# Opening on one head and a quarter of the first tile, with the second tile's load behind them

## What was changed

Head 0's weights of tile 0 now come with the small vectors as the first load, and the weights of heads 1 and 2 as another behind the second half of tile 0. The first half of tile 0 comes as two loads of 256 tokens. SyncE asks for tile 1 and what follows only when head 0's weights and the first 256 tokens have landed. The warm-up has 12 products instead of 17. Head 0's weights are rounded by VectorE; head 0 is multiplied in pieces of 256, 256 and 512 tokens, and heads 1 and 2 after it. The small operations on `lbl` and ScalarE's Exp and Sqrt move behind tiles 1 and 2.

```diff
+WARM = 12
+OPENING = ((0, 256), (256, 512), (512, 1024))
...
+        head_raw, small, rest_raw = F_own[:, 0:P], F_own[:, P:P + SMALL], F_own[:, P + SMALL:FCOLS + SMALL]
...
-            sp.dma_start(F_own[:, 0:FCOLS + KT + 2 * HEADS], w_first0).then_inc(first_loaded[0], 16)
+            sp.dma_start(F_own[:, 0:P + SMALL], w_first0[:, 0:P + SMALL]).then_inc(head_loaded, 16)
             sp.dma_start(X[0][:, HALF:T], x_t[0][:, HALF:T]).then_inc(x_loaded[0], 16)
+            sp.dma_start(rest_raw, w_first0[:, P + SMALL:FCOLS + SMALL]).then_inc(first_loaded[0], 16)
+            sp.wait_ge(head_loaded, 16)
+            sp.wait_ge(x_quarter_loaded[0], 16)
             for k in range(1, KT):
                 sp.dma_start(X[k], x_t[k]).then_inc(x_loaded[k], 16)
                 sp.dma_start(w_raw[:, first_cols(k)], w_first[:, first_cols(k)]).then_inc(first_loaded[k], 16)
...
-            act.dma_start(X[0][:, 0:HALF], x_t[0][:, 0:HALF]).then_inc(x_half_loaded, 16)
+            for q in range(2):
+                cols = slice(*OPENING[q])
+                act.dma_start(X[0][:, cols], x_t[0][:, cols]).then_inc(x_quarter_loaded[q], 16)
             act.wait_ge(const_ready, 2)
             act.activation(frms[:, 0:1], zero[:, 0:1], ACT.Exp).then_inc(warm_done, 1)
+            act.wait_ge(head_loaded, 16)
+            for part in range(len(OPENING)):
+                high_x(0, part)
             first_high(0)
-            high_x(0, 0)
-            high_x(0, 1)
-            act.wait_ge(lb_step, 3)
-            act.activation(lbl, lbl, ACT.Exp).then_inc(lb_exp, 1)
-            act.wait_ge(warm_done, 1)
-            act.activation(frms[:, 0:1], eps[:, 0:1], ACT.Sqrt).then_inc(warm_done, 1)
             for k in range(1, KT):
                 high_x(k)
                 first_high(k)
                 square_x(k - 1)
+                if k == 2:
+                    act.wait_ge(lb_step, 3)
+                    act.activation(lbl, lbl, ACT.Exp).then_inc(lb_exp, 1)
+                    act.wait_ge(warm_done, 1)
+                    act.activation(frms[:, 0:1], eps[:, 0:1], ACT.Sqrt).then_inc(warm_done, 1)
...
-            dve.wait_ge(first_loaded[0], 16)
-            dve.tensor_tensor(lbm[:], lbl[:, 0, :], lbl[:, 1, :], ALU.max).then_inc(lb_step, 1)
...
-            low_x(0, 0)
-            low_x(0, 1)
+            dve.wait_ge(head_loaded, 16)
+            dve.tensor_copy(v_hi[:, 0:P], head_raw).then_inc(head_hi, 1)
+            dve.wait_ge(head_hi, 1)
+            dve.tensor_tensor(v_lo[:, 0:P], head_raw, v_hi[:, 0:P].bitcast(f32), ALU.subtract).then_inc(head_lo, 1)
+            for part in range(len(OPENING)):
+                low_x(0, part)
             first_low(0)
...
+            def opening_products():
+
+                pe.wait_ge(head_hi, 1)
+                for part in range(len(OPENING)):
+                    cols = slice(*OPENING[part])
+                    pe.wait_ge(xhi_ready, part + 1)
+                    pe.matmul(F_BANK[0][:, cols], v_hi[:, 0:P], h_hi[:, 0, cols], start=part != 1, stop=False, skip_group_check=True)
+                    pe.wait_ge(head_lo, 1)
+                    pe.matmul(F_BANK[0][:, cols], v_lo[:, 0:P], h_hi[:, 0, cols], start=False, stop=False, skip_group_check=True)
+                    pe.wait_ge(xlo_ready, part + 1)
+                    pe.matmul(F_BANK[0][:, cols], v_hi[:, 0:P], h_lo[:, 0, cols], start=False, stop=False, skip_group_check=True)
+                for i, (w, h) in enumerate(((v_hi, h_hi), (v_hi, h_lo), (v_lo, h_hi))):
+                    pe.wait_ge(flo_ready if i == 2 else fhi_ready, 1)
+                    for half in range(2):
+                        cols = slice(half * HALF, (half + 1) * HALF)
+                        for head in range(1, FIRST):
+                            mm = pe.matmul(F_BANK[head][:, cols], w[:, head * P:(head + 1) * P], h[:, 0, cols],
+                                           start=i == 0, stop=False, skip_group_check=True)
+                return mm
...
-            keep_warm(17)
-            for k in range(KT - 1):
+            keep_warm(WARM)
+            opening_products().then_inc(a_done, 1)
+            for k in range(1, KT - 1):
                 first_products(k, (0, 1, 2)).then_inc(a_done, 1)
```

More of the change, by code:

```diff
@@ L190, in build_program @@
         K, G, AT, og = (region[:, i * D:(i + 1) * D] for i in range(4))
-        first_raw, small = F_own[:, 0:FCOLS], F_own[:, FCOLS:FCOLS + KT + 2 * HEADS]
+        SMALL = KT + 2 * HEADS
+        head_raw, small, rest_raw = F_own[:, 0:P], F_own[:, P:P + SMALL], F_own[:, P + SMALL:FCOLS + SMALL]
         g1 = small[:, 0:KT]
@@ L216, in build_program @@
         x_loaded = [sem(f"x_loaded{k}") for k in range(KT)]
-        x_half_loaded = sem("x_half_loaded")
+        x_quarter_loaded = [sem(f"x_quarter_loaded{q}") for q in range(2)]
+        head_loaded = sem("head_loaded")
         first_loaded = [sem(f"first_loaded{k}") for k in range(KT)]
@@ L227, in build_program @@
         xhi_ready, xlo_ready, sq_ready, acc_ready = sem("xhi_ready"), sem("xlo_ready"), sem("sq_ready"), sem("acc_ready")
+        head_hi, head_lo = sem("head_hi"), sem("head_lo")
         fhi_ready, flo_ready, a_done = sem("fhi_ready"), sem("flo_ready"), sem("a_done")
@@ L283, in prepared @@
         def prepared(k):
-            return k + 2
+            return k + len(OPENING)
         TOT = {1: F_own[:]}
@@ L379, in high_x @@
             def high_x(k, part=None):
-                cols = slice(0, T) if part is None else slice(part * HALF, (part + 1) * HALF)
-                act.wait_ge(x_half_loaded if part == 0 else x_loaded[k], 16)
+                cols = slice(0, T) if part is None else slice(*OPENING[part])
+                act.wait_ge(x_quarter_loaded[part] if part in (0, 1) else x_loaded[k], 16)
                 act.activation(h_hi[:, k, cols], X[k][:, cols], ACT.Copy, scale=g1[:, k:k + 1]).then_inc(xhi_ready, 1)
@@ L390, in first_high @@
                 act.wait_ge(first_loaded[k], 16)
-                act.activation(v_hi[:, first_cols(k)], w_raw[:, first_cols(k)] if k else first_raw, ACT.Copy).then_inc(fhi_ready, 1)
+                if k:
+                    act.activation(v_hi[:, first_cols(k)], w_raw[:, first_cols(k)], ACT.Copy).then_inc(fhi_ready, 1)
+                else:
+                    act.activation(v_hi[:, P:FCOLS], rest_raw, ACT.Copy).then_inc(fhi_ready, 1)
             def split(unit):
@@ L609, in first_low @@
                 dve.wait_ge(fhi_ready, k + 1)
-                dve.tensor_tensor(v_lo[:, first_cols(k)], w_raw[:, first_cols(k)] if k else first_raw, v_hi[:, first_cols(k)].bitcast(f32),
-                                  ALU.subtract).then_inc(flo_ready, 1)
+                if k:
+                    dve.tensor_tensor(v_lo[:, first_cols(k)], w_raw[:, first_cols(k)], v_hi[:, first_cols(k)].bitcast(f32),
+                                      ALU.subtract).then_inc(flo_ready, 1)
+                else:
+                    dve.tensor_tensor(v_lo[:, P:FCOLS], rest_raw, v_hi[:, P:FCOLS].bitcast(f32), ALU.subtract).then_inc(flo_ready, 1)
             def split(unit):
@@ L619, in _ @@
             dve.memset(ones, 1.0).then_inc(ones_ready, 1)
-            dve.wait_ge(first_loaded[0], 16)
-            dve.tensor_tensor(lbm[:], lbl[:, 0, :], lbl[:, 1, :], ALU.max).then_inc(lb_step, 1)
-            dve.wait_ge(lb_step, 1)
-            for r in range(2):
-                dve.tensor_tensor(lbl[:, r, :], lbl[:, r, :], lbm[:], ALU.subtract).then_inc(lb_step, 1)
-            low_x(0, 0)
-            low_x(0, 1)
+            dve.wait_ge(head_loaded, 16)
[4 more added lines that the diff above has]
+                low_x(0, part)
             first_low(0)
@@ L630, in _ @@
                 first_low(k)
+                if k == 1:
+                    dve.tensor_tensor(lbm[:], lbl[:, 0, :], lbl[:, 1, :], ALU.max).then_inc(lb_step, 1)
+                    dve.wait_ge(lb_step, 1)
+                    for r in range(2):
+                        dve.tensor_tensor(lbl[:, r, :], lbl[:, r, :], lbm[:], ALU.subtract).then_inc(lb_step, 1)
                 if k > 1:
@@ L945, in first_products @@
                         cols = slice(half * HALF, (half + 1) * HALF)
-                        if i < 2 and (half == 0 or k == 0):
-                            pe.wait_ge(xlo_ready if i else xhi_ready, prepared(k) if k else half + 1)
+                        if i < 2 and half == 0:
+                            pe.wait_ge(xlo_ready if i else xhi_ready, prepared(k))
                         for head in range(FIRST):
                             mm = pe.matmul(F_BANK[head][:, cols], w[:, k * FCOLS + head * P:k * FCOLS + (head + 1) * P], h[:, k, cols],
-                                           start=(k == 0 and i == 0), stop=(k == KT - 1 and i == 2), skip_group_check=True)
+                                           start=False, stop=(k == KT - 1 and i == 2), skip_group_check=True)
                 return mm
@@ L1258 @@
```

(2 more changed lines are left out.)

## The program it belongs to

```python
def hybrid_layer(x, norm_g, w_in, pool_w, pool_scale, lb, rec_norm_g, w_out):
    h = rmsnorm(x, norm_g)
    proj = jnp.einsum('btd,de->bte', h, w_in)            # 1024 -> 6144
    # pool_in, pool_gate, q, f_logit, i_in, rec_gate are slices of proj
    y_pool = causal_multiscale_pool(pool_in, pool_w, pool_scale) * jax.nn.silu(pool_gate)
    f = lb + (1.0 - lb) * jax.nn.sigmoid(f_logit)
    rec = hgrn2_chunked(heads(jax.nn.silu(q)), heads(1.0 - f), heads(i_in), heads(jnp.log(f)))
    # per-head rmsnorm of rec, times rec_norm_g
    y_rec = rec * jax.nn.silu(rec_gate)
    return x + jnp.einsum('bte,ed->btd', jnp.concatenate([y_pool, y_rec], -1), w_out)
# and a final rmsnorm; x is (1, 1024, 1024), 8 heads of 128
```

## The kernel as it stood

| what | value |
|---|---|
| median of 3 executions | 292.96 us |
| the profiled execution's own time | 292.91 us |
| its span on the slowest core | 291.1 us |
| TensorE matmuls busy | 282.6 us, 97% |
| VectorE, ScalarE busy | 198.0 us (68%), 138.3 us (48%) |
| first warm-up product | 1.05 us |
| TensorE idle before the first real product | 1.8 us |

### Profiler output for the unedited kernel

How to read it: one execution, slowest core, us unless ns; L and a number is a source line. 1 busy time by engine, 2 the same in 40 slices (tenths; PEclk the granted TensorE clock), 3 DMA queues, 4 the chain that set the end, 5 groups by cost and what they waited for, 6 DMA issues and landing times.

```text
span 291.1 us, 4140 instructions; the slowest of 8 cores (288.6 to 291.1 us)
## 1 busy us (share of the span) xinstructions
PE 282.6 (97%) x1666; PEld 239.3 (82%) x1666; DVE 198.0 (68%) x234; ACT 138.3 (48%) x170; POOL 1.5 (1%) x8
## 2 busy tenths in 40 slices
PE   8899999999999999999999999999999999999992
PEld 7688888888888889888898888888888888888881
DVE  0599869996997583567653685779766875443692
ACT  2999366222344356263464523244552743324672
POOL 0000000000000000000100000000000000000000
PEclk9999999999999999999999999999999999999997
DMA  6994355242005742635646423144065152993001
GB/s 129 320 328 173 144 154 157 72 144 75 0 0 216 218 135 82 218 106 182 217 138 225 133 86 122 64 143 179 12 207 215 34 188 93 347 334 93 2 0 72
DMA packets 13986, 41.90 MB, mean 144 GB/s; under 512 B 1552, under 2 KB 4368, under 8 KB 13968
## 3 DMA queue, kind: packets, MB, share of 16 engines
q1 hardware_dynamic: 13680, 41.12, 44.0%
q10 hardware_dynamic: 288, 0.52, 0.9%
HBM read 41.11 MB, written 0.52 MB: 143 GB/s over the span
## 4 chain that ended last, share of the span: by engine, by line
PE 95%; DMA 2%; ACT 1%; DVE 0%; issue 0%
PE BW L1016 30%; PE BZ L994 11%; PE BZ L1038 8%; PE BX L1085 8%; PE BY L1113 4%; PE BX L1051 4%; PE BX L949 4%; PE BX L994 4%; PE BW L949 4%; PE BW L994 4%; PE BX L1038 4%; PE BY L949 4%; DMA F_own<-w_first 2%; PE BY L1103 2%; PE BX L1065 1%; PE BY L1134 1%
## 5 line engine op out<-in xcount | busy, mean ns | idle before, releaser
L616 DVE TENSOR_TENSOR w_lo<-w_raw,w_hi 128x1024 fp32r<-128x1024 f32 x51 | 61.7, 1222 | 48.1 <-ACT w_hi L406 47.3
L406 ACT ACTIVATE w_hi<-w_raw 128x1024 fp32r<-128x1024 f32 x51 | 53.6, 1058 | 38.2 <-DMA w_raw<-w_units 12.9
L1016 PE MATMUL BW<-v_hi,h_hi 128*128 128x512 f32 x128 | 51.7, 404 | 0.0
L1016 PE MATMUL BW<-v_lo,h_hi 128*128 128x512 f32 x128 | 49.9, 390 | 0.0
L1016 PE MATMUL BW<-v_hi,h_lo 128*128 128x512 f32 x128 | 49.9, 390 | 0.0
L1016 PEld LDWEIGHTS BW<-v_lo,h_hi 128*128 128x128 f32 x128 | 24.0, 188 | 5.2
L459 ACT ACTIVATE v_pre<-BW,rin 128x512 f32<-128x512 f32 x14 | 9.6, 688 | 38.8 <-PE BW L1016 38.8
L1016 PEld LDWEIGHTS BW<-v_hi,h_hi 128*128 128x128 f32 x128 | 24.1, 188 | 4.6
L1016 PEld LDWEIGHTS BW<-v_hi,h_lo 128*128 128x128 f32 x128 | 24.1, 188 | 4.3
L440 ACT ACTIVATE FS<-FS 128x1024 f32<-128x1024 f32 x8 | 8.5, 1061 | 19.6 <-DVE FS L667 19.5
L677 DVE TENSOR_TENSOR_SCAN FS<-FS,zero 128x896 f32<-128x896 f32 x8 | 16.2, 2019 | 0.3
(11 more groups left out here) (211 smaller groups left out, 529.6 us busy)
## 6 DMA issues: line engine op xcount, KB each, us to landing
w_raw<-w_units SPq DMA_DIRECT2D x59, 512.0 KB, 4.6
rinB<-gains SPq DMA_DIRECT2D x3, 512.0 KB, 4.6
kT<-w_units SPq DMA_DIRECT2D x3, 512.0 KB, 7.1
w_raw<-w_first SPq DMA_DIRECT2D x7, 192.0 KB, 10.2
kT<-x_t SPq DMA_DIRECT2D x2, 512.0 KB, 8.5
v_own<-x_t SPq DMA_DIRECT2D x1, 512.0 KB, 10.3
S<-x_t SPq DMA_DIRECT2D x1, 512.0 KB, 10.0
Q<-x_t SPq DMA_DIRECT2D x1, 512.0 KB, 10.5
```

The costliest lines, as they stand in the source:

```text
L406: act.activation(like_raw(split_target(unit, w_hi, v_hi), n), raw(n), ACT.Copy).then_inc(hi_ready, 1)
L616: dve.tensor_tensor(like_raw(split_target(unit, w_lo, v_lo), n), raw(n), like_raw(split_target(unit, w_hi, v_hi), n).bitcast(f32), ALU.sub ...
L1016: mm = pe.matmul(BW[:, t % 2 * HALF:(t % 2 + 1) * HALF], x[:, k, tile], w[:, cols], start=(k == 0 and i == 0), stop=(k == KT - 1 and i == ...
```

## On the chip

New time over old: 1.0026, so close to no change.

The changed kernel takes 293.44 us in the median. Against the kernel before, run beside it, the ratio is 1.0026 with a 95% interval of 1.0016 to 1.0037: 0.26% slower, some 0.76 us, within the 2% that counts as a difference, but clear of the noise. The forecast was 291.9 us.

The account below looks back on a forecast made before the run. The prediction took TensorE, busy for 97% of the span, to bound the kernel. From 292.96 us it subtracted 1.2 gained at tile 1 and added 0.1 lost at the norm: 291.9 us, range 290.7 to 293.8.

Parts of the forecast that it names:

- The opening pieces land near 5.4 us and products start near 6.1: Opening: first data shrinks from 460 KB to 206 KB, landing near 5.4 us; products start near 6.1 instead of 8.72.
- The shorter warm-up costs nothing: Opening: the twelve warm-up products end before the first pieces are ready for products near 6.1 us, so shortening costs nothing.
- TensorE wants tile 1 at 10.9, and the stream stays unbroken from there on: After tile 0: TensorE wants tile 1 at 10.9 us; later tiles need 4.1 us of products against 2.4 of loading and conversion.
- Tile 1 is ready at 11.7, a gain of 1.2 us: Start of tile 1: requested at 5.4 us, landed at 10.4, ready about 11.7 after conversions, against 12.90 before; gain 1.2 us.
- The norm's chain follows TensorE and loses 0.1 us: Norm, from the sum of squares to the rinB copy: part of the chain follows TensorE, losing 0.1 us of the gain.
- The spare time assumed there: Norm before the change: rinB's first half was taken as ready half a microsecond before the stream needed it at 43.4 us.
- Slower only if tile 1 takes 8 us to land, 295.3 us: Tile 1, requested late, takes 8 us, lands at 13.5, is ready at 15.2; kernel 295.3 us; chance of slower 0.02.

## Afterwards

### Why the prediction was wrong

It forecast 291.9 us: tile 1 would begin 1.2 us earlier, and 0.1 us of that would be lost at the norm. The kernel became 0.26% slower (293.44 us, ratio 1.0026).

- **The opening pieces land near 5.4 us and products start near 6.1.** Right, a little cautious: SyncE saw them landed at 4.80 us on the slowest core, the products start at 5.46 us there and at 5.1 to 6.2 on all. (The pieces are 76 and 128 KB, 204 together and not 206.)
- **The shorter warm-up costs nothing.** Right: with 17 products put back into a kernel that differs from the changed one only in where Exp and Sqrt stand, it took 292.50 us against 292.70 with 12 (five and eleven executions, on different chips). But neither is the early start worth anything by itself: with 17 products TensorE still waited 0.7 and 1.0 us for tile 1 on the cores that got it last.
- **TensorE wants tile 1 at 10.9, and the stream stays unbroken from there on.** Right: the last product of tile 0 started at 10.67 us, and from tile 1 to the transposes of the squares TensorE took 24.5 to 24.7 us on every core of every kernel. VectorE needs 2.8 us for each of these tiles where the sum had 2.4, still less than the products' 4.1.
- **Tile 1 is ready at 11.7, a gain of 1.2 us.** Mis-sized, and added up wrongly: its own terms, landing at 10.4, two conversions of 0.66 and 0.5 for the weights, make 12.2 and a gain of 0.7 us. On the slowest profiled core tile 1 began at 11.99, 0.9 us earlier than before, and on another at 12.36, nearly where the late cores had it before (12.44 to 12.90). The tile itself landed before 9.08 on the slowest core; its weights, the next load in the queue, landed only before 11.41, and the sum had no term for their landing. I took the 4.6 us that is the median of the 59 weight loads, plus a little, and one core as a picture of all. The measured time is that of the slower core of each pair. On the one that got tile 1 last, SyncE's two waits for the first pieces leave the load queue nearly empty: 45 GB/s from 6 to 8 us, against 256 without those waits; on the other three late cores it was 209 to 259, with a shorter hole or none. In the kernel before, tile 1 was already waiting to be used, by about 0.6 us; the head start of 3.3 us could not be passed through a load with no more to spare. Loading only half of tile 1 did not bring its weights sooner after the request (6.2 to 6.5 us either way; 292.71 against 292.70 us), so it is not the bytes. That it is the hole is argued from the moved bytes and from what taking the waits out gives, below.
- **The norm's chain follows TensorE and loses 0.1 us.** This step failed, and it is the one that turned the sign. The chain does not follow TensorE alone; after the change it hangs on VectorE's queue. The change moves ScalarE's small Exp and its Sqrt, with a table load of 1.28 us (the block), from ahead of tile 1's conversion, which kept ahead of TensorE all the same, to between tiles 2 and 3. The sum never mentioned that move. The block takes 1.6 us (15.95 to 17.56), and with tile 2 some 0.4 us late VectorE is 1.63 us behind at tile 3 (18.73 against 17.10) and never makes it up. Head 4's weights are requested only when the last tile's weights are split, so they too come late, their split ends at 38.8 us, and the sum of squares waits behind it although its input is ready about 37.7. TensorE then waits for the inverse norm: from the transposes to head 3 it took 6.77 us instead of 5.89, 0.9 us lost on this core where 0.1 was forecast. The spare time assumed there was also misread: before the change the first half of the inverse norms was copied by 42.97 us and head 3 began at 43.28, 0.3 us and not half a microsecond.
- **Slower only if tile 1 takes 8 us to land, 295.3 us.** The way to the slow side that I named was a much later tile 1. That is not what happened; the way taken, a stream that is off the critical path falling behind, was not among those named.

The main cause of the outcome is the moved block of Exp and Sqrt. With that block alone moved on into ScalarE's idle time, and all else of the change in place, the kernel took 292.70 us, ratio 1.0000 (0.999 to 1.0009), against 293.44 us and 1.0026: the whole slowdown by the ratios, 0.7 us by the medians. Without the waits in the load queue the block's cost is larger, 293.5 against 292.21 us. Letting VectorE sum the squares before it splits head 4's weights, with the block where the change puts it, gave 293.12 us, ratio 1.0011 (1.0002 to 1.0021), and took TensorE's waits at the norm away.

What keeps the kernel from gaining is the second cause, the waits in the load queue. Once the block is out of the way, taking them out gives another 0.49 us (292.21, ratio 0.9986, 0.9971 to 1.0002), and as long as the block stands it gives nothing (293.5 against 293.44). The two delays lie in parallel: TensorE's stream waits for tile 1, VectorE's for the block, and the later of them decides at the norm. Even with both out of the way the time stays 0.3 us above the forecast.

Left open: why one core of each pair gets its first data late, and how much of the block's larger cost without the waits comes from head 4's weights, which then take up to 5.3 us from the end of the last tile's split to their conversion instead of 3.3 to 4.0.

### What to carry to other kernels

When an edit lets the critical engine start earlier, list every instruction that the edit moves on the other engines, and follow their queues to the next place where the critical engine needs them: VectorE, idle for 32% of the span, had 0.9 us to spare at the norm here, and a block of 1.6 us on ScalarE, which feeds it, used that up. A wait in a load queue that protects the first pieces can cost a hole for those behind; look at the moved bytes in that stretch, on the slowest core. And read all cores before sizing a gain, for the time is that of the core that gets its data last.

### What the hardware showed beside

- A load queue that a wait has let run empty takes some 2 us to fill: with the waits in place, in all profiles, the cores that asked for tile 1 at 5.3 us or later moved 26 to 67 GB/s from 6 to 8 us, and those that asked at 4.8 or earlier 188 to 377.
- A 512 KB load took longer where the other core of the pair asked for its own at nearly the same time. From the end of VectorE's split of the last tile's weights, which releases the 512 KB request for head 4's weights, to ScalarE's conversion of them, the slower core took 4.3 to 5.3 us in the 12 pairs less than 1.2 us apart, and 3.3 to 3.8 in 12 of the 13 pairs more than 2 us apart (4.2 in the other). This is read from eight profiled executions; no run isolates it.
- The switch from Exp to Sqrt takes 1.28 us for the load and 1.61 us from the first small Exp to the next conversion. ScalarE: Activation LUTs of the Trainium skill, section What ACT_TABLE_LOAD costs, states about 1283 ns for the load, and this trace agrees (1.28); it adds a drain of about 1380 ns, an amount that the 1.61 us here leave no room for.
- TensorE's granted clock fell to half, 1.2 GHz, once in the profiles of the opening, 2 us after it had taken up work from a gap of 0.86 us, and stayed so for about 3.2 us, at a cost of some 1.7 us to that core (my estimate: eight products in 3.6 us instead of 1.8). In the kernel before, it had idled 1.8 us before the first product and kept its clock, so the gap alone does not bring it; what does was not shown.
